# A table of homes for the modulation weight units, another order on ScalarE, and dense filler products between the table transposes

**Trace summary.** One profiled execution on the slowest core, in us unless ns is written; L12 is line 12 of the kernel. 1 busy time (PEld: TensorE's weight loads), 2 busy tenths in 40 slices (PEclk: granted clock), 3 DMA queues, 4 the chain that ended last, 5 costly groups with the idle time before them and its releaser, 6 DMA issues.

```text
span 1654.0 us, 19636 instructions
## 1 busy us (share of the span) xinstructions
PE 1419.4 (86%) x8150; PEld 1145.7 (69%) x8150; DVE 1149.6 (70%) x935; ACT 910.5 (55%) x770; POOL 57.5 (3%) x98
## 2 busy tenths in 40 slices
PE   4598555857999853999999999999999999999991
PEld 2486223317999742788888888888888888888881
DVE  6897800025545335588888888889888888889883
ACT  5573130123343231577776767777777767678661
POOL 0003101000000001000000000000000000000001
PEclk9566768877999975899999999999999999999996
DMA  7903998579754414599999999999999999999972
GB/s 310 153 1 133 285 284 308 216 272 382 280 190 173 154 56 174 194 383 368 393 378 376 393 371 373 399 377 361 410 368 369 400 374 374 397 376 373 382 276 90
DMA packets 96673, 493.13 MB, mean 298 GB/s; under 512 B 20112, under 2 KB 31632, under 8 KB 43072
## 3 DMA queue, kind: packets, MB, share of 16 engines
q1 hardware_dynamic: 75488, 453.44, 72.9%
q10 hardware_dynamic: 13904, 16.26, 3.8%
q0 software_dynamic: 7184, 22.08, 3.5%
HBM read 471.85 MB, written 19.90 MB: 297 GB/s over the span
## 4 chain that ended last, share of the span: by engine, by line
PE 80%; DMA 8%; DVE 6%; ACT 2%; issue 1%; POOL 1%; SPq 1%; ACTq 0%; DVEq 0%; POOLq 0%
PE bank L1098 12%; PE bank L1102 12%; PE bank L1099 12%; PE bank L1125 6%; PE bank L1126 6%; PE bank L1130 6%; DMA s_mem<-ada_w 5%; PE bank L890 3%; PE bank L1006 3%; PE bank L1007 3%; PE bank L1011 3%; PE bank L987 2%; PE bank L836 2%; PE bank L1110 1%; PE bank L1033 1%; PE bank L1034 1%
## 5 line engine op out<-in xcount | busy, mean ns | idle before, releaser
L1383 DVE TENSOR_TENSOR w_lo<-weight_ring,w_hi 128x2048 fp32r<-128x2048 f32 x369 | 824.2, 2286 | 76.7 <-ACT w_hi L648 76.1
L648 ACT ACTIVATE w_hi<-weight_ring 128x2048 fp32r<-128x2048 f32 x369 | 685.7, 1915 | 70.6 <-PE bank L1130 55.5
L1098 PE MATMUL bank<-w_hi,x_hi 128*128 128x512 f32 x896 | 355.9, 397 | 1.4 <-DVE x_lo L1503 1.4
L1099 PE MATMUL bank<-w_hi,x_lo 128*128 128x512 f32 x896 | 350.3, 391 | 0.0
L1102 PE MATMUL bank<-w_lo,x_hi 128*128 128x512 f32 x896 | 240.7, 391 | 1.2 <-DVE w_lo L1383 1.2
L1102 PEld LDWEIGHTS bank<-w_lo,x_hi 128*128 128x128 f32 x896 | 168.8, 188 | 36.9 <-DVE w_lo L1383 1.7
L1098 PEld LDWEIGHTS bank<-w_hi,x_hi 128*128 128x128 f32 x896 | 169.2, 189 | 35.8 <-DVE x_lo L1503 1.8
L1099 PEld LDWEIGHTS bank<-w_hi,x_lo 128*128 128x128 f32 x896 | 169.3, 189 | 33.5
L1125 PE MATMUL bank<-w_hi,h_hi 128*128 128x512 f32 x448 | 175.2, 391 | 1.4 <-DVE h_lo L1498 1.4
L1126 PE MATMUL bank<-w_hi,h_lo 128*128 128x512 f32 x448 | 174.4, 389 | 0.0
L762 ACT ACTIVATE late_mem<-bank 128x512 f32<-128x512 f32 x56 | 33.5, 598 | 189.9 <-PE bank L1102 189.9
(11 more groups left out here) (241 smaller groups left out, 1278.5 us busy)
## 6 DMA issues: line engine op xcount, KB each, us to landing
weight_ring<-e_gate SPq DMA_DIRECT2D x112, 1024.0 KB, 7.4
weight_ring<-e_up SPq DMA_DIRECT2D x112, 1024.0 KB, 8.1
weight_ring<-e_down SPq DMA_DIRECT2D x112, 1024.0 KB, 7.1
s_mem<-ada_w SPq DMA_DIRECT2D x48, 1024.0 KB, 7.5
weight_ring<-w_gate SPq DMA_DIRECT2D x11, 1024.0 KB, 5.9
weight_ring<-w_up SPq DMA_DIRECT2D x11, 1024.0 KB, 6.7
weight_ring<-w_down SPq DMA_DIRECT2D x11, 1024.0 KB, 4.8
expert_rows<-late_mem POOLq DMA_DIRECT2D x1, 8192.0 KB, 52.7
```

The source lines that it names most:

```text
L648: nc.scalar.activation(w_hi[:, u % NPIECE], ring[:, u % NSLOT], ACT.Copy).then_inc(S("high"), 1)
L1098: mm(dst, x_hi[:, 4 * half + k, 0:P], wh[:, k], start=half == 0 and k == 0, stop=False)
L1099: mm(dst, x_lo[:, 4 * half + k, 0:P], wh[:, k], start=False, stop=False)
L1383: tt(w_lo[:, u % NPIECE], ring[:, u % NSLOT], w_hi[:, u % NPIECE].bitcast(F32), SUB).then_inc(S("low"), 1)
```

**Starting point.**

| what | value |
|---|---|
| time, median of 3 runs | 1668.78 us (1668.66 to 1669.55) |
| the profiled execution's own time | 1655.65 us |
| its span | 1654.0 us |
| mean granted TensorE clock | 0.905 of full speed |
| busy: PE (TensorE matmul) | 1419.4 us, 86% |
| busy: DVE (VectorE) | 1149.6 us, 70% |
| busy: ACT (ScalarE) | 910.5 us, 55% |
| DMA | 493.13 MB, mean 298 GB/s |

**Task.**

```python
def ada_params(cond, w, b):
    m = jax.nn.silu(cond) @ w + b
    return jnp.split(m[..., None, :], N_MOD, axis=-1)
...
for i in range(DEPTH):
    sh_m, sc_m, g_m, sh_f, sc_f, g_f = ada_params(c, ada_w[i], ada_b[i])
    csh_m, csc_m, ... = ada_params(c_ctx, ada_w[i], ada_b[i])
    u_lat = modulate(rms_norm(h_lat, norm_mix[i]), sh_m, sc_m)
    ...
    h_lat = h_lat + g_m * y_lat          # y_lat: s5_mixer (i = 0), pool_mixer (i = 1)
    h_lat = h_lat + g_f * ffn(modulate(rms_norm(h_lat, norm_ffn[i]), sh_f, sc_f))
return rms_norm(h_lat, norm_final)

# s5_mixer, each direction: lam_bar = exp(lam * step), b_bar = ((lam_bar - 1) / lam) * b
# h = linear_recurrence(u @ b_bar, lam_bar); y += real(h @ c)
# s5_glu: z = gelu(y); z * sigmoid(z @ glu_w + glu_b)
```

**Patch.** Each of the 48 modulation units gets its home from a table: the first eight have eight homes of their own, units 8 to 11 four, 12 to 21 two, 22 to 29 four, 30 to 37 eight, and the last ten four. Some homes lie in memory that other stages free, so that their first loads wait for those stages; four homes lie in later weight buffers. Four units move ahead of the table's products on TensorE, two more between them, and filler products (`keep_busy`, whose results are used by nobody) stand between the last transposes of E. All `e_matmul` now follow all `E_transpose`. On ScalarE and GpSimd the handling of the second and third modulation row moves ahead, the first two evacuations of E are set into the modulation of the rows, and the high parts of the first feed-forward weights move behind the norm. The first two feed-forward loads are issued ahead of the last ten units. The diff, cut to its core:

```diff
@@ homes of the kernel tables
-        T_sb = at(pw_off, 4, 2, 240, of=s5_mem)
-        T_mid = at(pw_off + 1920, 8, 2, GW, of=s5_mem)
-        DD = at(pw_off + 2176, GROUPS // 4, GW, of=s5_mem)
-        sc = at(pw_off + 2432, 2, 2, GROUPS, of=s5_mem)
-        Lp = at(pw_off + 2688, 2, 2, GROUPS, of=s5_mem)
+        T_sb = at(pw_off + 1152, 4, 2, 240, of=s5_mem)
+        T_mid = at(pw_off, 8, 2, GW, of=s5_mem)
+        DD = at(pw_off + 256, GROUPS // 4, GW, of=s5_mem)
+        sc = at(pw_off + 512, 2, 2, GROUPS, of=s5_mem)
+        Lp = at(pw_off + 768, 2, 2, GROUPS, of=s5_mem)
@@ homes of the modulation weight units
-        ring_a = [at(x, 2048, of=s5_mem) for x in (e_off + 4096, e_off + 6144, ring_off, ring_off + 2048)]
-
-        def ada_slot(u):
-
-            if u < KT:
-                return u % NADA, u // NADA + 1
-            return 2 + u % 2, (u - KT) // 2 + 3
+        ADA_AT = dict(e0=e_off + 4096, e1=e_off + 6144, r0=ring_off, r1=ring_off + 2048, x0=16384, x1=18432, x2=20480, x3=22528,
+                      a0=ring_off - 4096, a1=ring_off - 2048, w0=25664, w1=27712, w2=29760, w3=31808)
+        ADA_IN = ("e0 e1 r0 r1 x0 x1 x2 x3  e0 e1 r0 r1  r0 r1 r0 r1 r0 r1 r0 r1 r0 r1  a0 a1 r0 r1 a0 a1 r0 r1"
+                  "  w0 w3 w1 w2 a0 a1 r0 r1  w0 w3 w1 w2 w0 w3 w1 w2 w0 w3").split()
+
+        def ada_ring(u):
+
+            return at(ADA_AT[ADA_IN[u]], 2048, of=s5_mem)
+
+        def ada_loads(u):
+
+            return ADA_IN[:u + 1].count(ADA_IN[u])
+
+        def ada_before(u):
+
+            same = [v for v in range(u) if ADA_IN[v] == ADA_IN[u]]
+            return same[-1] + 1 if same else 0
@@ SyncE
-                    slot, loads = ada_slot(u)
-                    if u >= NADA:
-                        sp.wait_ge(S("ada_used"), u - (NADA if u < KT else NRING) + 1)
-                    sp.dma_start(ring_a[slot], ada_w[l, k * P:(k + 1) * P, r * 2048:(r + 1) * 2048]).then_inc(ada_full[slot], 16)
+                    slot = ADA_IN[u]
+                    if ada_before(u):
+                        sp.wait_ge(S("ada_used"), ada_before(u))
+                    elif slot in ("a0", "a1"):
+                        sp.wait_ge(S("tk_done"), 8)
+                        sp.wait_ge(S("t_out"), 128)
+                    elif slot in ("w0", "w3"):
+                        sp.wait_ge(S("y_done"), 2)
+                    elif slot in ("w1", "w2"):
+                        sp.wait_ge(S("z_out"), 128)
+                    sp.dma_start(ada_ring(u), ada_w[l, k * P:(k + 1) * P, r * 2048:(r + 1) * 2048]).then_inc(ada_full[slot], 16)
 
             ada_load(0, KT)
             sp.wait_ge(S("xn_pe"), KT)
             for j, src in enumerate((c_re, c_im)):
                 sp.dma_start(C_sb[:, j], src).then_inc(S("c_in"), 16)
+            ada_load(KT, KT + 4)
...
-            ada_load(KT, 31)
+            ada_load(KT + 4, 30)
 
             glu_v = glu_w.rearrange("(k p) n -> p k n", p=P)
             sp.wait_ge(S("m_done"), 8)
-            sp.dma_start(glu_sb[:, 0:KT - 1], glu_v[:, 0:KT - 1]).then_inc(S("glu_in"), 16)
             sp.wait_ge(S("mod_out"), 128)
-            sp.dma_start(glu_sb[:, KT - 1:KT], glu_v[:, KT - 1:KT]).then_inc(S("glu_in"), 16)
+            sp.dma_start(glu_sb[:, :], glu_v).then_inc(S("glu_in"), 16)
             sp.dma_start(hlat, x_in.rearrange("(t p) n -> p t n", p=P)).then_inc(S("x_again"), 16)
-            ada_load(31, ADA_UNITS)
-            sp.wait_ge(S("y_done"), 2)
-            sp.dma_start(at(P, 3, P), consts[:, 1:4]).then_inc(S("consts_in"), 16)
-            sp.wait_ge(S("z_out"), 128)
-
-            sp.wait_ge(S("z_in"), 32)
-            sp.wait_ge(S("rows_a"), 96)
-            sp.dma_start(poolw, pool_w.rearrange("g (k p) n -> p g k n", p=P)).then_inc(S("pool_in"), 16)
-            sp.dma_start(rt_sb, router.rearrange("(k p) n -> p k n", p=P)).then_inc(S("pool_in"), 16)
 
             ffn_w = {"gate": w_gate, "up": w_up, "down": w_down}
 
@@ -317,10 +323,21 @@
                 u = ffn_unit(kind, c)
                 if u >= NSLOT:
                     sp.wait_ge(S("low"), u - NSLOT + 1)
+                elif u == 2:
+                    sp.wait_ge(S("ada_used"), ADA_UNITS)
                 sp.dma_start(ring[:, u % NSLOT], ffn_w[kind][c]).then_inc(full[u % NSLOT], 16)
 
+            ada_load(30, 38)
+            sp.dma_start(at(P, 3, P), consts[:, 1:4]).then_inc(S("consts_in"), 16)
             ffn_load("gate", 0)
             ffn_load("up", 0)
+            ada_load(38, ADA_UNITS)
+            sp.wait_ge(S("z_out"), 128)
+
+            sp.wait_ge(S("z_in"), 32)
+            sp.dma_start(poolw, pool_w.rearrange("g (k p) n -> p g k n", p=P)).then_inc(S("pool_in"), 16)
+            sp.dma_start(rt_sb, router.rearrange("(k p) n -> p k n", p=P)).then_inc(S("pool_in"), 16)
+
             for c in range(1, NF0):
@@ GpSimd
             kernels_to_dram(0)
+            mod_out(1)
+            bias_in(2)
             for b in range(4, 8):
                 kernels_sum(b)
             kernels_to_dram(1)
-            mod_out(1)
-            bias_in(2)
@@ ScalarE: mod_channels is the first part of the old modulate; e_evac(0) no longer waits for ada_used
-            xn_evac()
+            act.wait_ge(S("b_dif"), 1)
+            nc.scalar.activation(B_nim[:, 0:GROUPS], B_nim[:, 0:GROUPS], ACT.Copy, scale=-1.0).then_inc(S("b_nim"), 1)
             act.wait_ge(S("pow_ready"), 1)
             powers_out(pwE, Npow[:, 1:CH + 1, 0], "W_out")
-            act.wait_ge(S("b_dif"), 1)
-            nc.scalar.activation(B_nim[:, 0:GROUPS], B_nim[:, 0:GROUPS], ACT.Copy, scale=-1.0).then_inc(S("b_nim"), 1)
+            xn_evac()
             mod_evac(0)
-            modulate()
-            for b in range(6):
+            mod_channels()
+            modulate(0, 2)
+            E_evac(0)
+            modulate(2, 4)
+            E_evac(1)
+            modulate(4, KT)
+            for b in range(2, 8):
                 E_evac(b)
-            e_evac(0)
-            E_evac(6)
-            e_evac(1)
-            E_evac(7)
             act.wait_ge(S("V_ready"), 1)
             powers_out(pwG, V_tab[:, :, 0], "V_out")
-            for b in range(2, 8):
+            for b in range(8):
                 e_evac(b)
             for b in range(4):
                 kernels_evac(b)
+            mod_evac(1)
             kernels_evac(4)
             kernels_evac(5)
             toeplitz_in(0)
             kernels_evac(6)
             kernels_evac(7)
-            mod_evac(1)
             start_states(1, 0, 1)
             toeplitz_in(1)
+            mod_evac(2)
             toeplitz_in(2)
             start_states(2, 1, 16)
             toeplitz_in(3)
-            mod_evac(2)
             start_states(3, 16, 28)
             start_states(4, 28, NCH)
             y_gelu(0)
             act.wait_ge(S("glu_pe"), 4)
-            ffn_high("gate", 0)
-            ffn_high("up", 0)
-
             squares(hlat, u_tok, small[:, 8:10], "sq1", "h1")
             act.wait_ge(S("ms1"), 1)
             nc.scalar.activation(small[:, 8:10], small[:, 8:10], ACT.Sqrt).then_inc(S("rt1"), 1)
+            act.wait_ge(S("ada_used"), 38)
+            ffn_high("gate", 0)
+            ffn_high("up", 0)
             mod_evac(5)
@@ TensorE
-            ada(0, 4)
+            def keep_busy(n):
+
+                for _ in range(n):
+                    mm(psum(5, 4, P), ident, ident.unsqueeze(1).to_broadcast([P, 4, P]), start=True, stop=True)
+
             x_transpose()
-            ada(4, 8)
+            ada(0, 8)
             mod_transpose()
-            for b in range(6):
-                E_transpose(b)
-            e_matmul(0)
+            E_transpose(0)
+            E_transpose(1)
+            E_transpose(2)
+            ada(8, 9)
+            E_transpose(3)
+            ada(9, 10)
+            keep_busy(1)
+            E_transpose(4)
+            ada(10, 11)
+            keep_busy(1)
+            E_transpose(5)
+            ada(11, 12)
+            keep_busy(1)
             E_transpose(6)
-            e_matmul(1)
+            keep_busy(2)
             E_transpose(7)
-            for b in range(2, 8):
+            keep_busy(3)
+            for b in range(8):
                 e_matmul(b)
-            u = 8
-            for b in range(0, 8, 2):
+                if b % 4 == 3:
+                    ada(12 + b // 4, 13 + b // 4)
+            for b in range(8):
                 kernels(b)
-                kernels(b + 1)
-                ada(u, u + 2)
-                u += 2
-            ada(u, u + 3)
-            u += 3
+                ada(14 + b, 15 + b)
             for b in range(8):
                 inside(b)
-                if b < 7:
-                    ada(u, u + 1)
-                    u += 1
-            ada(u, 31)
+                ada(22 + b, 23 + b)
             from_states(0)
             from_states(1)
-            ada(31, 35)
+            ada(30, 32)
 
 
             def transpose_rows(src, done, read, base, first=0):
@@ -979,7 +1007,7 @@
```

(33 more changed lines are left out.)

**After the run.** New time over old: 0.9706, so faster.

| | kernel before | changed kernel |
|---|---|---|
| time, median (lowest to highest of 4 runs) | 1668.72 us (1663.01 to 1669.55) | 1618.87 us (1616.14 to 1620.24) |
| ratio, 95% interval | | 0.9706 [0.9681, 0.9732] |
| profiled execution's span | 1654.0 us | 1618.7 us |

A forecast was written before the change was run, and what follows sets the result against it. In the first 400 us no engine is full; in-order TensorE keeps stopping for modulation units (77.2 us of load waits). Gains of 25 + 6 + 12 + 5 = 48 us, cut to 43 for colliding transfers, gave 1626 us, range 1603 to 1653.

The forecast's parts named there:

- The tail: Before the first feed-forward product: feed-forward weights loaded early take away an 8.39 us load and the copies behind it, about 12 us.
- the middle stages: Up to the end of from_states: fewer TensorE waits for unit loads and an earlier Toeplitz load together gain about 25 us.
- The gated unit: In the gated unit, the new table of homes gains 6 us more.
- the E stage: Fillers give e_matmul full speed for a few blocks only, all eight now behind the last transpose: about 5 us net gain.
- The cause named first: Six more units done before the kernels stage, in the E stage's idle transfer time; part of the 25 us.
- the step on the Toeplitz load: The second Toeplitz load, issued at 199.66 us behind a modulation row, no longer has that row in front; part of the 25 us.
- a way to end slower: Eight products stay at 0.50 clock; two homes for units 12 to 21 and ScalarE's copies delay kernels: about 1678 us, chance 0.07.

**Why the prediction was right in its total and wrong in two of its terms.**

The prediction gave 1626 us, in a range from 1603 to 1653, and 1618.87 us was measured. Its sum was 25 + 6 + 12 + 5 = 48 us, cut to 43. The tail came out, and the middle stages by one of two traces of the kernel before. The gated unit was sized at a third of what it gave, and the E stage (the transposes of the table E and e_matmul) was given the wrong sign; these two misses go in opposite directions, so that the total came out so near is in part luck.

**The main cause.** TensorE works in order and used to stop for 1 MB units of modulation weights; it now stops for 22.3 us in place of 77.2. What that was worth differs by stage (TensorE's waits: who waited for what, us, times, longest us; the kernel before, then the changed one). Up to the end of e_matmul:

```profile
PE bank L836 <- DMA s_mem<-ada_w: 18.4, 4, 16.0
```

```profile
PE bank L877 <- ACT s_mem L506: 18.2, 1, 18.2
```

Here the waits for units went and one for the normalised rows took their place: the first transpose of E starts at 49.27 us before and at 49.20 us after, so nothing was gained. From there to from_states:

```profile
PE bank L836 <- DMA s_mem<-ada_w: 34.4, 15, 6.0
PE bank L922 <- DMA common_mem<-kernel_scratch: 4.5, 1, 4.5
```

```profile
PE bank L855 <- DMA s_mem<-ada_w: 10.8, 2, 7.9
PE bank L941 <- DMA common_mem<-kernel_scratch: 19.9, 2, 17.5
```

Of 23.6 us of waits for units that went, 15.4 us came back as waits for the Toeplitz matrices. In the gated unit 11.2 us of waits went and nothing took their place.

Each of three parts was undone alone in the changed kernel. With two homes again for units 30 to 47 the kernel took 1639.49 us, 20.6 us more: this is the largest part. With units 8 to 29, their first homes and the handling of their rows back as before it took 1633.27 us, 14.4 us more. With the first feed-forward loads and their copies back behind the units and ahead of the norm it took 1632.87 us, 14.0 us more. Against them stands the new order of e_matmul: with the old one the kernel took 1607.74 us, 11.1 us less than the changed kernel. 20.6 + 14.4 + 14.0 - 11.1 = 37.9 us; the ratios to the kernel before, run beside each, give 18.5 + 19.6 + 13.2 - 14.2 = 37.1 us (of 1667 us). The medians differ by 49.85 us, so some 12 us are not covered by these four; whether they lie in parts that were not undone alone (the eight homes of the first eight units, the gated unit's weights in one load) or in how the parts act together is not shown. The two profiled executions differ by only 35.3 us since the first one of the kernel before was a fast one: a second ran 10.9 us longer, all of it ahead of the first feed-forward product.

**Middle stages, forecast 25 us, measured 14.7 (25.7 from the second trace of the kernel before).** The prediction took this as the gain up to the end of from_states, from the units moved ahead, more homes and an earlier Toeplitz load; the E stage ahead had a term of its own. From the end of e_matmul to the end of from_states it was 127.5 us (138.5 in the second trace) and is 112.8. The end of from_states itself moved by only 2.9 us from the first trace (267.0 to 264.1), since the E stage ahead grew by 11.8 us. The cause named first was right: with units 8 to 29, their first homes and their rows put back the stage between e_matmul and from_states took 107.6 us, where it is 92.6 in the changed kernel and 108.5 before; 5.8 of the 15.0 us are the products of units that now lie elsewhere. The middle homes had no part in it: with two homes from the thirteenth unit on, from_states started at 244.4 us against 243.9. And the step on the Toeplitz load was a misreading. There are four such loads of eight transfers each. The issue at 199.66 us was part of the third, which waits for the products of the first matrices and of no modulation row; the second, which stands behind a row, was issued from 175.79 us on. The kernel before:

```profile
197.83 4.30 ACTq L567 DMA_DIRECT2D common_mem<-kernel_scratch  x8
```

In the changed kernel a row does stand in front of the third load, but it costs 2 us at most: the products that the load has to wait for ended at 207.0 us, the row came at 208.9. The issue of the eight transfers then took 11.89 us in place of 4.30, the last one landed at 231.4 us, and TensorE waited 17.50 us for the matrices:

```profile
208.92 0.60 ACT L482 ACTIVATE s_mem<-bank 128x512 f32<-128x512 f32 x1 [18.52 <-PE bank L865]
208.98 11.89 ACTq L586 DMA_DIRECT2D common_mem<-kernel_scratch  x8
231.47 0.85 PE L941 MATMUL bank<-common_mem,s_mem 128*32 128x128 f32 x3 [17.50 <-DMA common_mem<-kernel_scratch]
```

With the units and rows back at their old places no row stands in front of this load, its issue took 16.90 us, and TensorE waited even longer:

```profile
211.36 16.90 ACTq L585 DMA_DIRECT2D common_mem<-kernel_scratch  x8
237.92 3.41 PE L940 MATMUL bank<-common_mem,s_mem 128*32 128x128 f32 x15 [19.12 <-DMA common_mem<-kernel_scratch]
```

So it is not the row that holds TensorE up here, but the time that the load takes from its first issue to its landing. What makes it longer than before is not shown.

**Gated unit, forecast 6 us, measured 17.7 (20.5 from the second trace).** This is the term that was sized wrong. The forecast counted part of the waits and put the slower products behind them at nothing. The stage had 11.2 us of waits, and after each the products ran at the lower clock level (1.2 GHz) for a time: one glu matmul record took 592 ns at the median but up to 1222 ns. Without the waits the clock went from 0.88 to 1.00 and the same 148 records took 37.50 in place of 44.01 us. So the price of the waits was 11.2 + 6.5 = 17.7 us. In the second trace of the kernel before the two parts were 11.7 and 8.8 us, at a clock of 0.82; with two homes for the late units in the changed kernel 11.5 and 11.3 us, at 0.80. The Trainium skill's page "TensorE: Matmul & The Clock Gate", section "HAM oscillation — how this bites in real kernels", describes this pattern, a wait for a transfer after which the next tile starts at the lower clock. This case's traces agree: 0.88, 0.82 and 0.80 with waits, 1.00 without.

**Tail (from the gated unit to the first feed-forward product), forecast 12 us, measured 10.8.** The forecast was that the first feed-forward weights, loaded early, no longer hold up the copies and what follows them. With the loads and copies put back the tail grew by 39.9 - 26.2 = 13.7 us; ScalarE sat idle 16.81 us for the weights ahead of the norm. The mechanism and the size were right.

**E stage, forecast 5 us gained, measured 11.8 us lost (14.5 from the second trace).** The prediction hoped that fillers would carry the full clock into e_matmul for a few blocks. It lasted for one: the first block took 3.68 us, then ScalarE, which copied powers first, held TensorE up for 4.26 us, and the other seven blocks ran at 0.50 in 48.2 us. With the first two blocks copied out ahead of the powers that gap was 0.62 us, e_matmul ended 5.5 us earlier, and the clock still stood at 0.50 from 102 us on. Without any filler the kernel took 1619.45 us, the same within the intervals. Most of the loss is order: two blocks used to run between the last transposes, where TensorE waited for VectorE anyway. With them back there e_matmul ended at 143.4 us, not 151.3. Of the 11.8 us, 1.8 us are the unit between the blocks, work moved from later.

The prediction named a way to end slower: all e_matmul at the 0.50 clock, together with a kernels stage that two homes and the rows hold up. The first half came true for seven of the eight blocks; the second did not, as the waits for units in that stage fell from 34.4 to 10.8 us.

What stays open: why executions of the kernel before differ by 10 us ahead of the feed-forward block. The second trace shows longer middle stages at a clock of 0.72 against 0.74, but not what made it so. Open too is why the third Toeplitz load takes longer to issue in the changed kernel, and what it would be worth to put an end to that.

**What to carry to other kernels.**

A wait for a transfer in the middle of dense products costs its length and the slower products behind it: here 11.2 us of waits cost 17.7 us, and more buffers, which kept the transfers going (392 GB/s against 184), took both away. Where an engine works in order, move the units that it will wait for into the stretch where another engine sets the pace and transfers stand still; and look at what leaves that stretch in exchange, as e_matmul did here at a cost of 11 us by the medians. Add up waits by stage before counting on them: 18.4 of the 77.2 us bought nothing here, as another wait stood behind them. Fillers that raise the clock are worth nothing where another engine sets the pace and the products behind them lose it again.

**What the runs showed of the hardware.**

- e_matmul, products of 64 columns with a 128x128 weight load each, kept TensorE busy for 6.00 of every 6.00 us from 102 to 150 us (one modulation unit lies between), and the granted clock stood at 0.50 (the 1.2 GHz level). It came into this stretch from 1.00 with a gap of 4.26 us and, with two blocks copied out earlier, with one of 0.62 us; both ended at 0.50. The Trainium skill's page "TensorE: Matmul & The Clock Gate", section "Part 1: The HAM clock gate (the "warmup" mystery)", says that busy stretches bring the full clock. By that rule this stage should have run at 1.00; here the measurement differs, and decides.
- The profiled execution of the kernel before took 1655.65 us at a mean clock of 0.905, a second one 1666.48 us at 0.903, and unprofiled runs 1660.14 to 1673.14 us at 0.901 to 0.897. From the first feed-forward product to the end it was 1267.7 and 1266.9 us in the two traces; the first 400 us made the difference. One trace of the kernel before is one draw of some 10 us here.
- Eight homes for units 30 to 37 had a price of their own: z's load from DRAM took 10.21 us on the chain, and TensorE waited 8.3 us for it, just ahead of the gated unit. With two homes for units 30 to 47 it took 4.14 us, TensorE waited 5.8 us, and from the start of from_states to the gated unit it was 40.8 us in place of 45.0.
